# Short unread matmuls around the first norm, and a new order of the norms, weights and constants beside it

### What is the reference?

```python
def swiglu(h, w_gate, w_up, w_down):
    return (jax.nn.silu(h @ w_gate) * (h @ w_up)) @ w_down

x = x + 0.5 * swiglu(rms_norm(x, norm_ffn1[l]), ffn1_w_gate[l], ffn1_w_up[l], ffn1_w_down[l])
h = rms_norm(x, norm_mix[l])
proj = h @ w_in[l]                  # split into v, gate_b, gate_c, u
y_a = gate_b * causal_depthwise_conv(gate_c * v, conv_w[l])
y_b = ...                           # trailing means of u, one linear map per group
x = x + jnp.concatenate([y_a, y_b], axis=-1) @ w_out[l]
x = x + 0.5 * swiglu(rms_norm(x, norm_ffn2[l]), ffn2_w_gate[l], ffn2_w_up[l], ffn2_w_down[l])
return rms_norm(x, norm_final)
```

### Which lines change?

Eight unread matmuls of 512 columns behind the first tile's norm (`NWARM`) go; unread matmuls of 128 columns come ahead of, among and behind the sums of A's squares, in the numbers that `FILL` lists, and each follows its square. B1's squares wait for A's exponential, and its sums stand in TensorE's order before the sixth chunk of the first products. The first slab of weights follows the first piece of A's x, not the second; three small constants are loaded later, behind a product. For the second group C's, Dt's and E's squares follow other products, and the x of Dt and E is issued one slab later. At the end E's last chunks are finished and stored in four pairs, not as 1, 2, 2, 2, 1. `sq` has 8 buffers, not 6.

```diff
@@ -40,9 +40,11 @@
 NSLOT = 6
 SLOT = 4096
 NROT = 6
-NSQ = 6
-NWARM = 8
-GATE = 1
+NSQ = 8
+
+
+FILL = (24, 0, 10, 0, 10, 0, 4, 0, 20)
+GATE = 0
 NSILU = 3
 
 G_FFN1, G_MIX, G_FFN2, G_FINAL = 0, 1, 2, 3
@@ -525,15 +527,14 @@
                 o = x_ap(t, c) if final else like_x(t, h_ap(t, c))
                 if paired:
 
-                    if c % 2 == 0 or c == DC - 1:
-                        n = 1 if c in (0, DC - 1) else 2
-                        lo = c + 1 - n
+                    if c % 2:
+                        n, lo = 2, c - 1
                         pair = x_ap(t, lo, n).rearrange("p (c w) -> p c w", c=n)
                         regs = [r for k in range(n) for r in x_reg(t, lo + k)]
                         S.add("dve", lambda e, t=t, pair=pair, W=W, n=n: e.tensor_tensor(
                             out=pair, in0=pair, in1=rstd_ap(t).unsqueeze(1).broadcast_to([128, n, W]), op=ALU.mult),
                             reads=regs + rstd_reg(t), writes=regs, name="fin", cost=ns_dve(n * W))
-                        store_chunks(t, lo, n, "act" if lo in (1, 5) else "sp")
+                        store_chunks(t, lo, n, "act" if c % 4 == 3 else "sp")
                     continue
                 S.add("dve", lambda e, t=t, c=c, gi=gi, o=o: e.scalar_tensor_tensor(
                     out=o, in0=x_ap(t, c), scalar=gains[:, gi, c:c + 1], in1=like_x(t, rstd_ap(t)),
@@ -567,7 +568,7 @@
             o = kc * 512 + gu * 256 + fi * 128
             return ring[:, slot, o:o + 128]
 
-        def gu_work(s, slot, t, nf):
+        def gu_work(s, slot, t, nf, halfway=None):
 
 
             fi = 0
@@ -576,6 +577,8 @@
                 bl = [[next_bank(), next_bank()] for k in range(take)]
                 if nf:
                     for kc in range(DC):
+                        if kc == 5 and halfway:
+                            halfway()
                         for k in range(take):
                             for gu in range(2):
                                 mm_one(bl[k][gu], t.W, gu_l(slot, kc, gu, fi + k), h_ap(t, kc), kc == 0, kc == DC - 1,
@@ -804,8 +807,9 @@
         for t in tiles:
             t.sq = []
 
-        def load_const(dst, src, reg, k, eng="sp"):
-            S.add(eng, lambda e: e.dma_start(out=dst, in_=src), writes=[reg], dma_key=("c", k), name="ldc", nbytes=16384)
+        def load_const(dst, src, reg, k, eng="sp", after=()):
+            S.add(eng, lambda e: e.dma_start(out=dst, in_=src), writes=[reg], dma_key=("c", k), name="ldc", nbytes=16384,
+                  extra_deps=after)
 
         def load_x(t, n=2, eng="sp", after=()):
 
@@ -824,18 +828,26 @@
                 norm_accum(t, c, behind=behind)
             norm_finish(t, G_FFN1, late=late, step=step)
 
-        def norm_by_pe(t, bank, late):
-
-            W = t.W
+        def fill(n, behind=()):
+            for k in range(n):
+                S.add("pe", lambda pe: pe.matmul(banks[NROT - 1][:, 0:128], lhsT=ones[:, :], rhs=ones[:, :], start=True, stop=True),
+                      reads=[("ones",)], writes=[("ps", NROT - 1)], name="fill", cost=100.0, extra_deps=behind)
+
+        def norm_by_pe(t, late, behind=(), fills=None):
+
+            W, bank = t.W, float_bank()
+            if fills:
+                fill(fills[0])
             for c in range(DC):
                 i = nxt("sq", NSQ)
-                S.add("act", lambda e, i=i, c=c: e.activation(out=like_x(t, sq[:, i, 0:W]), in_=x_ap(t, c), func=AF.Square),
-                      reads=x_reg(t, c), writes=[("sq", i)], name="sq", cost=ns_act(W))
+                op = S.add("act", lambda e, i=i, c=c: e.activation(out=like_x(t, sq[:, i, 0:W]), in_=x_ap(t, c), func=AF.Square),
+                           reads=x_reg(t, c), writes=[("sq", i)], name="sq", cost=ns_act(W), extra_deps=behind)
                 S.add("pe", lambda pe, i=i, c=c: pe.matmul(banks[bank][:, 0:W], lhsT=ones[:, :], rhs=sq[:, i, 0:W],
                                                          start=(c == 0), stop=(c == DC - 1)),
-                      reads=[("sq", i), ("ones",)], writes=[("ps", bank)], name="ss", cost=ns_pe(W), floating=True)
+                      reads=[("sq", i), ("ones",)], writes=[("ps", bank)], name="ss", cost=ns_pe(W))
+                if fills:
+                    fill(fills[c + 1], [op])
             norm_apply(t, bank, G_FFN1, False, late, 0.0)
-            return i
 
         A, B, C, Dt, E = tiles
         B1, B2 = B.part("B1", 0, 256, "l"), B.part("B2", 256, 256, "r")
@@ -847,25 +859,25 @@
         load_slab(("gu", 1, 2), parts=4)
         load_x(B2, 4, "pool")
         load_slab(("gu", 1, 3))
-        load_const(convw[:, :, :], convw_d[:, :, :], ("c_convw",), 1)
-        load_const(pscale[:, :], pscale_d[:, :], ("c_pscale",), 2)
-        load_const(invc[:, :, :], invc_d[:, :, :], ("c_invc",), 3)
-        last = norm_by_pe(A, float_bank(), -30000.0)
-        for k in range(NWARM):
-            S.add("pe", lambda pe: pe.matmul(banks[NROT - 1][:, :], lhsT=ones[:, :], rhs=sq[:, last, :], start=True, stop=True),
-                  reads=[("sq", last), ("ones",)], writes=[("ps", NROT - 1)], name="warm", cost=430.0)
-        norm_by_pe(B1, float_bank(), -20000.0)
-        table(AF.Silu, "silu", rstd_reg(B1))
+        norm_by_pe(A, -30000.0, fills=FILL)
+        a_norm = [[op for op in S.all if op.name == "exp"][-1]]
+        def norm_b1():
+            norm_by_pe(B1, -20000.0, behind=a_norm)
+            table(AF.Silu, "silu", rstd_reg(B1))
+
         first = [(0, A, 2), (0, B1, 1), (1, A, 1), (1, B1, 0), (2, A, 1), (2, B1, 0), (0, B2, 1), (1, B2, 0), (2, B2, 0)]
         for n, (s, t, nf) in enumerate(first):
             if n == 4:
                 initial_norm(B2, late=7000.0, step=300.0)
-            gu_work(s, get_slab(("gu", 1, s)), t, nf)
+            gu_work(s, get_slab(("gu", 1, s)), t, nf, halfway=norm_b1 if n == 0 else None)
         del slab_slot["gu", 1, 0]
         del slab_slot["gu", 1, 1]
         del slab_slot["gu", 1, 2]
         gateup(1, [A, B], 3, begin=3)
-        marks = {"scale": [[op for op in S.all if op.name == "gu"][-20]]}
+        marks = {"load": [[op for op in S.all if op.name == "gu"][-60]], "scale": [[op for op in S.all if op.name == "gu"][-20]]}
+        load_const(convw[:, :, :], convw_d[:, :, :], ("c_convw",), 1, after=marks["load"])
+        load_const(pscale[:, :], pscale_d[:, :], ("c_pscale",), 2)
+        load_const(invc[:, :, :], invc_d[:, :, :], ("c_invc",), 3)
         load_const(vsb[:, 0, :].rearrange("p (g c) -> p g c", g=4), poolw_d[:, :, :], ("vsb", 0), 4)
         for g in range(4):
             S.add("act", lambda e, g=g: e.mul(out=poolw[:, g, :], in_=vsb[:, 0, g * 128:g * 128 + 128], mul=pscale[:, g:g + 1]),
@@ -878,18 +890,20 @@
         gateup(2, [A, B], 3)
         load_x(C, after=[[op for op in S.all if op.name == "gu"][-40]])
 
-        def last_product():
-            return [[op for op in S.all if op.name == "gu"][-1]]
+        def product(k):
+            return [[op for op in S.all if op.name == "gu"][k]]
 
         def hook_d():
             load_x(Dt, 4, "pool")
             initial_norm(Dt, late=6000.0, step=300.0, behind=marks["D"])
 
-        initial_norm(C)
+        def hook_e():
+            load_x(E, 4, "pool")
+            initial_norm(E, late=6000.0, step=300.0, behind=product(-1))
+
+        initial_norm(C, behind=product(-1))
         down(2, [A, B], lambda t: norm_finish(t, G_FINAL, final=True, step=(300.0 if t is A else 800.0)))
-        gateup(1, [C, Dt, E], 5, hooks={
-            2: lambda: marks.update(D=last_product()), 3: hook_d, 4: lambda: load_x(E, 4, "pool"),
-            5: lambda: initial_norm(E, late=6000.0, step=300.0, behind=last_product())})
+        gateup(1, [C, Dt, E], 5, hooks={3: lambda: marks.update(D=product(-3)), 4: hook_d, 5: hook_e})
         down(1, [C, Dt, E], lambda t: norm_finish(t, G_MIX))
         w_in([C, Dt, E])
         w_out([C, Dt, E], False, lambda t: norm_finish(t, G_FFN2, late=8000.0, step=300.0))
```

### What does the profiler show before the change?

How to read it: one execution, slowest core, us unless ns; L and a number is a source line. 1 busy time by engine, 2 the same in 40 slices (tenths; PEclk the granted TensorE clock), 3 DMA queues, 4 the chain that set the end, 5 groups by cost and what they waited for, 6 DMA issues and landing times.

```text
span 1121.8 us, 17460 instructions; the slowest of 8 cores (1115.4 to 1121.8 us)
## 1 busy us (share of the span) xinstructions
PE 1101.4 (98%) x6388; PEld 626.0 (56%) x6388; DVE 413.1 (37%) x811; ACT 309.2 (28%) x640; POOL 55.8 (5%) x109
## 2 busy tenths in 40 slices
PE   6999999999999999999999999999999999999997
PEld 2654444444444444444446766675666676666666
DVE  3321112248773222132453222122787732222226
ACT  5411121124543114111253211111344521112123
POOL 3000000000100000000010000000000000000000
PEclk9999999999999999999999999999999999999999
DMA  9993221751862645326492662305508616323123
GB/s 198 183 156 64 52 52 27 117 89 35 137 131 39 116 76 130 54 39 113 97 232 62 112 130 52 53 12 107 123 1 132 132 31 120 65 53 53 26 52 152
DMA packets 20915, 101.12 MB, mean 90 GB/s; under 512 B 2784, under 2 KB 3040, under 8 KB 14816
## 3 DMA queue, kind: packets, MB, share of 16 engines
q0 software_dynamic: 15120, 84.97, 42.9%
q1 hardware_dynamic: 5280, 14.49, 3.7%
q10 hardware_dynamic: 432, 0.54, 0.1%
HBM read 171.27 MB, written 9.47 MB: 161 GB/s over the span
## 4 chain that ended last, share of the span: by engine, by line
PE 94%; DMA 4%; DVE 1%; ACT 0%; issue 0%; SPq 0%; POOL 0%; DVEq 0%; ACTq 0%; POOLq 0%
PE ps L464 85%; PE ps L472 9%; DMA ring<-wst 2%; DMA xs<-xT 1%; DMA outT<-xs 1%; PE ps L855 0%; DVE xs L538 0%; PE ps L512 0%; PE ps L834 0%; DVE xs L533 0%; ACT L519 0%; SPq L815 0%; ACT rstd L519 0%; ACT sq L832 0%; POOL xs L815 0%
## 5 line engine op out<-in xcount | busy, mean ns | idle before, releaser
L464 PE MATMUL ps<-hb,ring 128*128 128x512 bf16 (+2 forms) x3800 | 653.4, 334 | 2.7 <-DMA ring<-wst 2.7
L464 PEld LDWEIGHTS ps<-hb,ring 128*128 128x128 bf16 x3800 | 372.1, 98 | 279.1 <-issue 5.5
L464 PE MATMUL ps<-hid,ring 128*128 128x512 bf16 (+2 forms) x1808 | 327.2, 342 | 0.0
L562 DVE TENSOR_TENSOR hid<-silu,ps 128x512 bf16<-128x512 f32 (+2 forms) x226 | 128.3, 570 | 417.5 <-PE ps L464 383.7
L464 PEld LDWEIGHTS ps<-hid,ring 128*128 128x128 bf16 x1808 | 176.9, 98 | 146.1
L559 ACT ACTIVATE silu<-ps 128x512 f32<-128x512 f32 (+2 forms) x226 | 113.4, 504 | 435.5 <-PE ps L464 390.6
L486 ACT ACTIVATE sq<-xs 128x512 bf16<-128x512 f32 (+2 forms) x151 | 77.1, 527 | 277.2 <-DVE xs L619 236.9
L619 DVE SCALAR_TENSOR_TENSOR xs<-ps,xs 128x512 f32<-128x512 f32 (+2 forms) x80 | 46.9, 586 | 164.1 <-PE ps L464 160.6
L445 POOL DMA_DIRECT2D ring<-wst x98 | 52.0, 540 | 997.8 <-PE ps L464 786.9
L538 DVE SCALAR_TENSOR_TENSOR hb<-xs,gains_sb,rstd 128x512 bf16<-128x512 f32 (+2 forms) x128 | 70.1, 614 | 29.1 <-ACT rstd L522 29.0
L472 PE MATMUL ps<-hb,ring 128*128 128x512 bf16 (+2 forms) x456 | 80.0, 331 | 0.0
(11 more groups left out here) (51 smaller groups left out, 217.4 us busy)
## 6 DMA issues: line engine op xcount, KB each, us to landing
ring<-wst POOLq DMA_DIRECT2D x46, 1024.0 KB, 12.3
ring<-wst POOLq DMA_DIRECT2D x32, 704.0 KB, 7.2
ring<-wst POOLq DMA_DIRECT2D x8, 768.0 KB, 10.3
outT<-xs SPq DMA_DIRECT2D x12, 512.0 KB, 8.8
xs<-xT SPq DMA_DIRECT2D x10, 512.0 KB, 10.2
ring<-wst POOLq DMA_DIRECT2D x12, 256.0 KB, 15.4
xs<-xT POOLq DMA_DIRECT2D x4, 512.0 KB, 21.1
xs<-xT POOLq DMA_DIRECT2D x2, 528.0 KB, 5.8
```

Source lines behind the costliest of these rows:

```text
L464: ins = pe.matmul(banks[bank][:, 0:W], lhsT=l, rhs=r, start=(i == 0), stop=(i == n - 1))
L562: S.add("dve", lambda e, si=si, bu=bu, W=W, t=t, f=f: e.tensor_tensor(out=hid_ap(t, f), in0=silu[:, si, 0:W], in1=banks[bu][:, 0:W], op=AL ...
```

### How long did it take before?

| | before |
|---|---|
| time, median of 3 runs | 1125.05 us (1124.26 to 1125.41) |
| the profiled execution: time | 1123.42 us |
| the profiled execution: span of its slowest core | 1121.8 us (cores 1115.4 to 1121.8) |
| TensorE busy | 1101.4 us (98%) |
| VectorE, ScalarE, GpSimd busy | 413.1, 309.2, 55.8 us |
| chain that ended last | TensorE 94%, DMA 4%, VectorE 1% |

### Faster or slower?

The kernel needs nearly the same time, 0.35% less.

| | before | after |
|---|---|---|
| time, median | 1125.05 us | 1121.04 us |
| ratio of the times, 95% interval | | 0.9965 (0.9951 to 0.9978) |
| the profiled execution: time | 1123.42 us | 1121.04 us |
| its spans, eight cores | 1115.4 to 1121.8 us | 1116.5 to 1119.5 us |

What follows compares the result with a forecast made beforehand. TensorE was taken to bound the kernel once the first product has started, so only its waits or unread work could be saved. Head -1.0, middle -2.0 and last stores zero gave -3.0 us: 1122.0 us, range 1118.5 to 1125.5.

Steps and rivals of the forecast that it cites:

- the second group's weights: Start of the second group: most of TensorE's 2.7 us wait for weights should go, -2.0 us.
- The head: Before and among the first products: up to 2.7 us won, +0.9 and +0.8 given back, in sum -1.0 us.
- The room: Before the first product: it could start near 16.3 us instead of 18.99, so up to 2.7 us go.
- the earlier weights: First tile's load: weights start one piece of x earlier and share transfers with the rest of x, +0.9 us.
- The norm of the half tile B1: Among the first products: its eight chunks of 0.48 us come slower than the products use them, +0.8 us.
- The end: Last stores of the kernel: their regrouping was counted as zero.
- The strongest way to the other side: Slower, near 1128 us: first x delayed 3 us, TensorE waiting for the fourth tile's later x; chance of slower 0.11.
- The other half: Head, part of the slower case near 1128 us: earlier weights delay the first x by 3 us.

### Why was the prediction right in the sum and wrong in a term?

The forecast was 1122.0 us, 3.0 us faster; measured were 1121.04 us, 4.0 us faster. The sum was near by luck: two terms were off in opposite ways, and a third was left out.

**The main cause, the second group's weights: right place, size too small.** The prediction placed TensorE's one wait for weights (2.7 us on the slowest core) at the start of the second group (the tiles C, Dt and E), and said that most of it would go since the fourth tile's x now queues behind one more slab. With only the second group's part made, the kernel took 1119.69 us against 1124.65 before, a gain of 5.0 us; with everything but that part it took 1125.13 us, a ratio of 1.0007 (0.9998 to 1.0016). So this part is the whole gain, and the rest of the change costs 0.9 us (1120.60 us, the median of the whole change over the runs that the ratio takes, less 1119.69). Its core is the order on GpSimd's queue: moving only the two x loads behind one more slab gave 1120.68 us and left no wait for weights there. Before, the fourth slab stood behind an x load that may not start until the first tile's stores have landed, so it left at 564.9 us instead of 553.7, and it, two x loads and the fifth slab were then all issued within 2 us; the fifth took 25.8 us to land and came 2.7 us late. The term was 2.0 us because the prediction took most of the idle time, and nothing else, for the cost. After the wait the core ran at half clock for some 3 us:

```profile
592.00:594.00 2.00, 1.55 (x4) 0.58 (x5) 0.00 (x0) 0.00 (x0) 0.00 (x0) 0.64 0.99 233
594.00:596.00 2.00, 2.00 (x6) 0.76 (x5) 0.00 (x0) 0.00 (x0) 0.00 (x0) 0.51 0.91 195
596.00:598.00 2.00, 2.00 (x10) 0.87 (x9) 0.07 (x1) 0.60 (x1) 0.00 (x0) 1.00 0.28 57
```

(This is the kernel before on its slowest core; the last figures of a row are the granted clock, the DMA share and GB/s.) The 32 products behind the wait took 8.75 us where 32 others took 7.07. From the first to the last update of x this core needed 937.5 us, a core without the wait 932.7: the wait cost 4.8 us, not 2.7. Another core that waited 3.5 us and then ran at half clock lost 5.4; two that waited 2.6 and 2.9 us and kept the full clock lost 2.8 and 4.1, the latter with 0.7 us of another wait. The time is that of the slowest core, so the change is worth 5.0 us although the mean of the eight fell by only 2.2, from 935.0 to 932.8. The level of 0.5 is 1.2 GHz, and 1.0 is 2.4 GHz. The table of states in the Trainium skill's page "TensorE: Matmul & The Clock Gate", Part 1, has these two rates; the rows here agree, the 0.64 being most likely a stretch that holds both.

**The head: the sign was wrong, -1.0 forecast, +1.1 measured.** The first update of x by a down product stands at 176.8 us after (mean of eight cores) against 175.7 before, and the two kernels without the new head, with the second group's part or a piece of it, had 175.5 and 175.9. The first of the steps that failed shows in the kernel before, on its slowest core, where the last two squares of the first tile and the first of its normalised chunks start and what ended the wait before them:

```profile
12.63 1.15 ACT L832 ACTIVATE sq<-xs 128x512 bf16<-128x512 f32 x2 [0.77 <-DMA xs<-xT]
16.27 8.77 DVE L538 SCALAR_TENSOR_TENSOR hb<-xs,gains_sb,rstd 128x512 bf16<-128x512 f32 x16 [14.73 <-ACT rstd L522]
```

Three steps failed:

- The room was smaller than it was read, and it was read from one core. The prediction let the first tile's last square end at 13.27 us and a product start near 16.3, 2.7 us before the 18.99 of the chain. But that row is the first of the last two squares; the second ends at 13.78, and the first normalised chunk only starts at 16.27 (the two rows above). After the change a product starts 1.0 us behind the start of that chunk, on every core. So the room was 1.5 us on the slowest core, where the record of the first product starts at 18.8, and 1.1 on the mean of eight. The first product came at 16.7 instead of 18.0 on the mean: 1.3 us were won where the prediction counted 1.8 (2.7 less 0.9 for the later x).
- The weights were taken to be there in time. With the products 1.3 us earlier they were not: the first 20 products waited 0.9 us for the first slab (mean; 4.4 us from the first product to the half tile's sums on the core without such a wait, 5.2 on the mean). The 0.9 us that the earlier weights should cost the x is shown by no run: with the weights one piece later the first normalised chunk came at 15.3 us, against 15.7 and 15.4 in two executions with the weights early, a difference near the spread of the two; but then the first product itself waited for weights and started 0.6 us later than in after.
- The norm of the half tile B1 costs twice. Its eight sums stand among the first products, 0.87 us where three of them took 0.33 before. And its products lose 0.97 us: 0.70 because its normalised chunks come slower than the products use them, and 0.27 in a wait for VectorE's product of gate and up. The prediction had 0.8 for the chunks, which held, and nothing for the sums or that wait.

Together: 1.3 won, 0.9 + 0.5 + 1.0 lost, 1.1 us worse. That is arithmetic on the traces; no run took the head's pieces apart, nor the later constants and the two more buffers for squares.

**The end: counted as zero, 0.4 us worse.** From the last update of x to the end the cores took 8.2 us instead of 7.8. VectorE's last operations start 0.45 us after the exponential where they started 0.10 us after it; the chain of waits has this time as "issue", in which VectorE waited for nothing that the profile shows. With the same four stores but the second group as before it was 7.8 us, and with the second group's part alone 7.9, so neither does it alone; what does stays open.

**The strongest way to the other side** was that the fourth tile's later x leaves TensorE waiting. That did occur when the two x loads were moved alone, 0.4 to 1.7 us on four cores; with that tile's norm also placed later there was no wait. The other half, earlier weights that delay the first x by 3 us, did not occur: the first normalised chunk started at 15.7 us after and at 15.9 before (means of eight cores).

### What carries over to other kernels?

On a queue that issues in order, a load that must wait for its place holds up every load behind it: put first the one whose place is free soonest and whose user comes first. On several cores read a wait on each of them, and take its cost from the difference to a core without it (4.8 us here), not from its idle time (2.7 us). An earlier start of the products at the head is worth only what their weights allow, and the work that was moved from before them to among them (here the half tile's sums) has to be taken off.

### What did the runs show of the hardware that was not expected?

- A wait of TensorE can be followed by a stretch at half clock, and need not be: on the kernel before, a core that waited 2.7 us ran at 0.51 in the stretch from 594 to 596 us, while two others that waited 2.6 and 2.9 us showed 1.00 from 586 to 602 us.
- The short unread matmuls of the new head did not keep the full clock everywhere: from 8 to 14 us the granted clock stood near 0.50 on one core of after, and on five cores of the kernel with all of the change but the second group's part, where the old head had 1.00 on all eight. From 16 us on it was 1.00 again, and the first product came no later on those five cores (16.4 us on their mean, 16.5 on the other three).
- A transfer of 1 MB of weights took 25.8 us when issued at 566.5 us and 18.1 us when issued at 573.1 us, with the slab ahead of it on the queue already issued 19 us before, and the last tile's x behind it, not ahead.
